# One 512-column matmul for both halves of x under the high weights, in three kinds of slices

### What does this kernel compute?

```python
for i in range(DEPTH):                      # 2 layers
    h = rmsnorm(x, norm_w[i])
    proj = h @ w_in[i]                      # u, s5_gate, z, xbc, dt, q, k, v, att_gate, merge_logits
    y_s5 = s5_mixer(u, ...)                 # diagonal SSM, gelu, GLU
    y_s5 = y_s5 * silu(s5_gate)
    y_ssd = ssd_mixer(z, xbc, dt_raw, ...)
    y_att = window_attention(q, k, v, att_gate, ...)
    branches = einsum('blnw,nwd->blnd', stack([y_s5, y_ssd, y_att]), w_branch[i])
    merged = sum(sigmoid(merge_logits) * branches, axis=2)
    x = x + merged @ w_out[i]
```

### What does the change do?

The two halves of x lie side by side for each k, so that the high weights meet both in one matmul of 512 columns; the low weights meet the high half in one of 256 columns. A PSUM bank then holds two partial sums (columns 0 to 255: high weights by low half; 256 to 511: the rest), which are added when they are read. In input and sigmoid slices ScalarE copies the first sum to SBUF and VectorE adds the second; in output slices VectorE adds both one after the other to the old x. The 16 first slices of a layer keep the three matmuls. In the input slices VectorE takes the S5 pieces ahead of the remainder `lo`, and no longer behind it (`gelu_inner` and `gelu` stay behind).

```diff
-        h_hi = sb("h_hi", [P, KT, TOK], F32R)
-        h_lo = sb("h_lo", [P, KT, TOK], F32R)
+        h_both = sb("h_both", [P, KT, 2, TOK], F32R)
+        h_lo, h_hi = h_both[:, :, 0, :], h_both[:, :, 1, :]
...
@@ ScalarE
+            def part(n, done, count, half=ta):
+
+                e.wait_ge(pair_done, done)
+                e.wait_ge(joined, count)
+                W.settle()
+                e.activation(half[:], mm[:, n % 2, 0:256], ACT.Copy).then_inc(lo_part, 1)
...
                     for s in range(8):
+                        part(s, nb[0] + (s + 3), nj + s)
                         hi(nb, s + LEAD)
...
                 for n in range(12):
+                    if n < 8:
+                        part(n, nb[0] + (n + 3), nj + n, t5)
                     hi(nb, n + LEAD)
@@ VectorE
+            def join(out, n, count, order=lambda a: a, half=ta):
+
+                e.wait_ge(lo_part, count)
+                W.settle()
+                tt_(out, order(half[:]), order(mm[:, n % 2, 256:512]), ALU.add).then_inc(joined, 1)
+                e.wait_ge(joined, count + 1)
+                W.settle()
...
                     for s in range(8):
-                        e.wait_ge(pair_done, nb + (s + 3))
-                        tt_(flat(proj[:, bass.ds(I * 8 + (16 + s), 1), :]), mm[:, s % 2, 0:256], rstd[:], ALU.mult).then_inc(in_read, 1)
+                        to = flat(proj[:, bass.ds(I * 8 + (16 + s), 1), :])
+                        join(to, s, nj + (s + 1))
+                        tt_(to, to, rstd[:], ALU.mult).then_inc(in_read, 1)
 
                         if s == 6:
                             out()
-                        lo(nb, s + LEAD)
                         if s == 2:
                             taps()
                             back()
...
                         if s == 4:
                             forth()
                             states()
+                        lo(nb, s + LEAD)
                         if s == 6:
                             gelu_inner()
...
                     if n < 8:
-                        e.wait_ge(pair_done, nb + (n + 3))
-                        LV.mark(tt_(proj[:, SG + n, :], mm[:, n % 2, 0:256], rstd[:], ALU.mult), "sg_out" if n == 7 else f"sg{n}")
+                        join(proj[:, SG + n, :], n, nj + (n + 1), half=t5)
+                        LV.mark(tt_(proj[:, SG + n, :], proj[:, SG + n, :], rstd[:], ALU.mult), "sg_out" if n == 7 else f"sg{n}")
...
@@ VectorE, output slices (the last four alike)
-                        tt_(x_tile, mm[:, j % 2, 0:256], flat(x_old[:, bass.ds(I * 4 + j, 1), :]), ALU.add).then_inc(x_new, 1)
+                        tt_(x_tile, mm[:, j % 2, 0:256], flat(x_old[:, bass.ds(I * 4 + j, 1), :]), ALU.add).then_inc(x_part, 1)
+                        e.wait_ge(x_part, e.snap(L * 16 + I * 4 + (j + 1)))
+                        W.settle()
+                        tt_(x_tile, x_tile, mm[:, j % 2, 256:512], ALU.add).then_inc(x_new, 1)
@@ TensorE, pair
-                    ins = prod3(mm[:, j % 2, 0:256], w_hi[:, j % RAW, w], w_lo[:, j % RAW, w], h_hi[:, k, :], h_lo[:, k, :],
-                                k == 0, k == KT - 1)
+                    if not both:
+                        ins = prod3(mm[:, j % 2, 0:256], w_hi[:, j % RAW, w], w_lo[:, j % RAW, w], h_hi[:, k, :], h_lo[:, k, :],
+                                    k == 0, k == KT - 1)
+                        continue
+                    e.matmul(mm[:, j % 2, :], w_hi[:, j % RAW, w], h_both[:, k].rearrange("p a t -> p (a t)"), start=k == 0, stop=False)
+                    ins = e.matmul(mm[:, j % 2, 256:512], w_lo[:, j % RAW, w], h_hi[:, k, :], start=False, stop=k == KT - 1)
...
@@ TensorE, the 16 first slices of a layer
-                        pair(nb, n, first if n == 0 else None)
+                        pair(nb, n, first if n == 0 else None, both=False)
```

More of the change, by code:

```diff
@@ L36 @@
 N_SG, N_GLU, N_BR, N_OUT, N_LAYER = 96, 104, 108, 132, 148
+N_JOIN = 40
 BRANCHES = (1, 2, 0)
@@ L205, in program @@
         tz = sb("tz", [P, TOK])
-        ta = sb("ta", [P, TOK])
         kcur = sb("kcur", [P, TOK])
@@ L209, in program @@
         gt = sb("gt", [P, 2, WIDE])
+        ta = sb("ta", [P, TOK])
         tA = sb("tA", [P, TOK])
@@ L280, in program @@
         in_read = sem("in_read")
+        lo_part = sem("lo_part")
+        joined = sem("joined")
+        x_part = sem("x_part")
         gate_sum = sem("gate_sum")
@@ L696, in start @@
                 return e.snap(L * N_LAYER + I * g + off), e.snap((L * (N_LAYER // RAW) + I * (g // RAW) + (off // RAW + 1)) * 16)
+            e.sem_inc(joined, 1)
+            def part(n, done, count, half=ta):
[3 more added lines that the diff above has]
+                e.activation(half[:], mm[:, n % 2, 0:256], ACT.Copy).then_inc(lo_part, 1)
             def inv_sqrt(S_, name, out, logs, v, wait):
@@ L788, in _ @@
                     nb = start(L, N_IN, I, 8)
+                    nj = e.snap(L * N_JOIN + I * 8 + 1)
                     W.s5(L, I, 0)
                     for s in range(8):
+                        part(s, nb[0] + (s + 3), nj + s)
                         hi(nb, s + LEAD)
@@ L918, in glu_hi @@
                     LA.mark(e.activation(ys[:, SG + 2 * j:SG + 2 * j + 2, :], proj[:, 2 * j:2 * j + 2, :], ACT.Copy), f"glu_hi{j}")
+                nj = e.snap(L * N_JOIN + 33)
                 for n in range(12):
+                    if n < 8:
+                        part(n, nb[0] + (n + 3), nj + n, t5)
                     hi(nb, n + LEAD)
@@ L1353, in _ @@
                     nb = e.snap(L * N_LAYER + N_IN + I * 8)
+                    nj = e.snap(L * N_JOIN + I * 8)
                     W.s5(L, I, 0)
@@ L1493, in _ @@
                 nb = e.snap(L * N_LAYER + N_SG)
+                nj = e.snap(L * N_JOIN + 32)
                 def ssd_lo(q):
@@ L1607, in _ @@
                     e.wait_ge(pair_done, nb + (j + 3))
-                    tt_(proj[:, 12 + j, :], mm[:, j % 2, 0:256], x_old[:, 12 + j, :], ALU.add).then_inc(x_new, 1)
+                    tt_(proj[:, 12 + j, :], mm[:, j % 2, 0:256], x_old[:, 12 + j, :], ALU.add).then_inc(x_part, 1)
+                    e.wait_ge(x_part, made + (13 + j))
+                    W.settle()
+                    tt_(proj[:, 12 + j, :], proj[:, 12 + j, :], mm[:, j % 2, 256:512], ALU.add).then_inc(x_new, 1)
                     e.wait_ge(x_new, made + (13 + j))
@@ L1632, in prod3, with pair @@
                 return e.matmul(out, whi, xhi, start=False, stop=stop)
-            def pair(nb, j, before=None, after=None):
+            def pair(nb, j, before=None, after=None, both=True):
                 e.wait_ge(lo_done, nb + (j + 1 + RAW))
```

### What did one profiled run look like?

The page is one execution under the profiler, slowest core; times in us unless marked ns, Lnnn a source line. Parts: engine busy times, 40 slices in busy tenths (PEclk is TensorE's granted clock), DMA queues, the critical chain, the costliest instruction groups (busy, mean ns, idle before and its releaser), DMA issues.

```text
span 1970.7 us, 38606 instructions
## 1 busy us (share of the span) xinstructions
PE 1914.7 (97%) x13680; PEld 1706.1 (87%) x13680; DVE 1335.0 (68%) x1733; ACT 953.2 (48%) x1164; POOL 519.0 (26%) x578
## 2 busy tenths in 40 slices
PE   5999999999999999999999999999999999999998
PEld 5999999777777799889999999997777778988898
DVE  6957656777776658666578566667776866676656
ACT  5334333666656554333444344455656565543334
POOL 4215444152342000002312353424241410000033
PEclk9999999999999999999999999999999999999999
DMA  6445555545454447666554555555545454566656
GB/s 259 166 161 206 181 184 189 174 161 190 153 172 166 152 168 256 229 233 211 198 176 168 196 184 178 180 198 174 169 159 173 154 173 171 182 260 234 229 192 207
DMA packets 79444, 372.82 MB, mean 189 GB/s; under 512 B 20560, under 2 KB 27216, under 8 KB 40528
## 3 DMA queue, kind: packets, MB, share of 16 engines
q1 hardware_dynamic: 76560, 359.99, 52.5%
q0 software_dynamic: 1088, 6.80, 0.9%
q10 hardware_dynamic: 1696, 4.72, 0.6%
HBM read 351.80 MB, written 21.76 MB: 190 GB/s over the span
## 4 chain that ended last, share of the span: by engine, by line
PE 83%; DVE 7%; issue 4%; DMA 3%; POOL 1%; ACT 1%; SPq 1%; DVEq 0%; POOLq 0%; ACTq 0%
PE mm L1673 13%; PE mm L1675 13%; PE mm L1674 13%; PE mm L1630 12%; PE mm L1632 12%; PE mm L1631 12%; DMA raw<-in_stream 2%; DVE w_lo L1005 2%; PE by L1836 1%; PE b L1827 1%; PE b L1772 1%; PE b L1848 1%; PE b L1847 1%; POOL ssum L498 1%; DVE qh L1009 1%
## 5 line engine op out<-in xcount | busy, mean ns | idle before, releaser
L691 ACT ACTIVATE w_hi<-raw 128x2048 fp32r<-128x2048 f32 x299 | 571.7, 1913 | 695.8 <-DMA raw<-in_stream 686.3
L1005 DVE TENSOR_TENSOR w_lo<-raw,w_hi 128x2048 fp32r<-128x2048 f32 x299 | 695.9, 2328 | 231.2 <-ACT w_hi L691 222.2
L1630 PE MATMUL mm<-h_lo,w_hi 128*128 128x256 f32 x2240 | 645.6, 288 | 29.6 <-DVE w_lo L1005 15.0
L1632 PE MATMUL mm<-h_hi,w_hi 128*128 128x256 f32 x2240 | 638.6, 285 | 0.0
L1631 PE MATMUL mm<-h_hi,w_lo 128*128 128x256 f32 x2240 | 638.6, 285 | 0.0
L1630 PEld LDWEIGHTS mm<-h_lo,w_hi 128*128 128x128 f32 x2240 | 434.7, 194 | 34.6 <-issue 25.3
L1631 PEld LDWEIGHTS mm<-h_hi,w_lo 128*128 128x128 f32 x2240 | 434.8, 194 | 1.4 <-issue 1.0
L1632 PEld LDWEIGHTS mm<-h_hi,w_hi 128*128 128x128 f32 x2240 | 434.5, 194 | 0.0
L1673 PE MATMUL mm<-w_lo,h_hi 128*128 128x512 f32 x768 | 317.8, 414 | 0.0
L1675 PE MATMUL mm<-w_hi,h_lo 128*128 128x512 f32 x768 | 301.3, 392 | 0.0
L1674 PE MATMUL mm<-w_hi,h_hi 128*128 128x512 f32 x768 | 300.0, 391 | 0.0
(11 more groups left out here) (313 smaller groups left out, 2280.1 us busy)
## 6 DMA issues: line engine op xcount, KB each, us to landing
raw<-in_stream SPq DMA_DIRECT2D x300, 1024.0 KB, 4.8
gscr<-gt SPq DMA_DIRECT2D x48, 256.0 KB, 6.0
gin<-gscr SPq DMA_DIRECT2D x24, 512.0 KB, 5.7
bd<-in_bdense SPq DMA_DIRECT2D x16, 384.0 KB, 5.3
lam<-lscr SPq DMA_DIRECT2D x128, 32.0 KB, 2.7
x_old<-out POOLq DMA_DIRECT2D x2, 2048.0 KB, 9.3
out<-proj ACTq DMA_DIRECT2D x8, 512.0 KB, 6.4
proj<-in_x SPq DMA_DIRECT2D x4, 512.0 KB, 8.5
```

The lines of the kernel that those rows point to most:

```text
L691: e.activation(w_hi[:, j % RAW, :], raw[:, j % RAW, :], ACT.Copy).then_inc(hi_done, 1)
L1005: e.tensor_tensor(w_lo[:, j % RAW, :], raw[:, j % RAW, :], w_hi[:, j % RAW, :].bitcast(F32), ALU.subtract).then_inc(lo_done, 1)
L1630: e.matmul(out, whi, xlo, start=start, stop=False)
L1632: return e.matmul(out, whi, xhi, start=False, stop=stop)
```

### How fast was the old version?

| what | before |
|---|---|
| median of 3 runs | 1973.13 us |
| lowest | 1972.01 us |
| the profiled execution | 1972.46 us, span 1970.7 us |
| TensorE matmul busy | 1914.7 us (97%), 13680 matmuls |
| VectorE busy | 1335.0 us (68%) |
| ScalarE busy | 953.2 us (48%) |
| GpSimd busy | 519.0 us (26%) |
| mean granted clock of TensorE | 0.993 |

### What was expected?

The prediction took TensorE to bound the changed stages, through the step from one matmul to the next. From 1973 us it took 18 for shorter steps and added 2 for VectorE's second addition: 1957 us, 8 times in 10 between 1942 and 1972.

### Did it help?

Change in run time: -0.35%.

| | before | after |
|---|---|---|
| median | 1972.57 us | 1964.84 us |
| lowest | 1971.4 us | 1963.38 us |
| span of the profiled execution | 1970.7 us | 1962.0 us |

The ratio is 0.9965, 95% interval 0.9952 to 0.9978: 7 us faster, clear of noise, and far from 2%. Inside the forecast range (1942 to 1972 us), but a little under half of the gain that was forecast (1957 us). On another chip the changed kernel was timed once more: 1966.15 us, ratio 0.9962 (0.9949 to 0.9974).

The account below looks back on a forecast made before the run.

Parts of the forecast that it names:

- TensorE bounds the changed slices, so its step is what counts: Changed stages: TensorE is busy 97% of the span, matmuls follow without a gap, so the step between matmuls sets the time.
- the verdict (within 2%): Whole kernel: time within 2% of before, chance 0.88; faster by over 2% 0.07, slower by over 2% 0.05.
- A step of 0.23 + 0.12 = 0.35 us, 18 us in all: Input, sigmoid and output slices: a k step falls from 0.36 to 0.35 us; 1792 steps give 18 us less.
- Matmuls of the high weights would need one weight load less, and this could give up to 36 us: Changed slices: if hidden weight loads hold part of each step, 0.34 us a step is possible and the gain 36 us.
- Extra work of VectorE and ScalarE is absorbed, with about 2 us at the ends: Changed slices: buffers read ahead absorb the added copy and addition; only layer ends and kernel end cost about 2 us.
- The strongest way to the other side: Slices around S5 steps: ScalarE's in-order queue and table loads cost 3 us in 16 passes, 48 lost against 16 gained, 2005 us.
- The S5 pieces, taken as at most 2.2 us a slice: VectorE's work per slice: S5 pieces at most about 2.2 us, within 5.5 to 6 us in the fullest slices.

### Why was the prediction half right?

**The measured outcome and its main cause.** The kernel became 7.7 us faster (1972.57 to 1964.84) because a k step of the changed slices (one 128 x 128 block of weights) went from 0.360 to 0.353 us, 12.6 us over all stages with changed slices, and 3.8 us of it were lost again in the untouched GLU slices behind them. With the changed kernel's order of VectorE's work, but the old three matmuls, the kernel took 1976.8 us, 12 more than as changed; with the new matmuls and a single read per slice (one partial sum left out) it took 1957.0, 8 less than as changed. So the matmuls give 12 us and the split read takes 8. The few us that remain would be VectorE's new order, which was not run alone.

**TensorE bounds the changed slices, so its step is what counts: right.** It was busy 97% of the span before and after, and the direction and the verdict (within 2%) came out so.

**A step of 0.23 + 0.12 = 0.35 us, 18 us in all: mis-sized.** The term measured 12.6 us (12 by the usual step, some more in the 14 slices that ran at 0.3467 us, less the longer waits of the first input passes). The two rates were read from rows in which all matmuls had the same width. Put in turn, the pair takes 0.3533 us in most slices, not 0.35; against 0.360 that is 0.0067 a step and 1792 x 0.0067 = 12 us. With the same matmuls grouped by width the step was 0.348 us (0.229 + 0.119), so it was not the rounding of the two rates that failed, which to the third digit would have promised 21 us; it was the sum itself: in turn the pair costs 0.005 us more. With 12 and 4 in place of 18 and 2, the prediction's own sum gives 1973 - 12 + 4 = 1965 us. The Trainium skill (TensorE: Matmul & The Clock Gate, "Back-to-back issue gap") says that in a stream of weight loads and matmuls the spacing is set by both together. The traces show that order matters at equal work (0.348 against 0.353 us); that the weight load is what binds in the alternation, no run here shows.

**Matmuls of the high weights would need one weight load less, and this could give up to 36 us: no.** A load lasted 194 ns in the profile before, and a step with one load less became 7 ns shorter: nearly all of it was hidden already. Only 14 slices of 112 came near, at 0.3467 us.

**Extra work of VectorE and ScalarE is absorbed, with about 2 us at the ends: failed.** It took twice that in the kernel as changed, and elsewhere: not at the layer ends but in the GLU slices, 1.8 and 2.0 us. The prediction counted how far the product banks and the weights run ahead in the changed slices. There it was right but for the first input pass of a layer, where TensorE waited 3.2 us for VectorE's read, against 2.6 with a single read. It did not follow what else hangs on VectorE behind these slices. In the last sigmoid slices VectorE also does the SSD norm, the gates' transfer waits for the norm, and the next weights are queued behind that transfer. The split read made this chain 2.5 us late. The late weights held back their high part on ScalarE and, behind it, ScalarE's tanh of the gate products, and TensorE waited 1.5 us in each layer for the product bank that this tanh reads; it has no wait in these slices before the change, nor with a single read. That the split read is the cause is shown: with it and the old matmuls the GLU slices take 24.2 and 24.5 us, without it and with the new matmuls 22.8. That it would help to make the high part ahead of the copy of the first partial sum was my reading; with the two exchanged the GLU slices took 25.4 us, and the reading falls. Whether the hop over ScalarE or VectorE's second operation makes the chain late was not tried apart. ScalarE is then busy with the norm's logarithm and exponential, with a table load of 1.28 us between them; the Trainium skill (ScalarE: Activation LUTs, "What ACT_TABLE_LOAD costs") puts the load at about 1283 ns, and the trace agrees.

**The strongest way to the other side, VectorE and ScalarE late in the S5 slices by 3 us in 16 passes, 2005 us: did not happen, but it was near.** It was held off by the other half of the change. With the remainder ahead of the S5 pieces again, as before the change, and all else new, TensorE waited 20.6 us for the S5 state in 8 passes and the kernel took 1988.5 us, slower than before the change. The new order belonged to the change, and the prediction gave it no number; beside the split read it was worth about 23 us, three times the net gain. The S5 pieces, taken as at most 2.2 us a slice, lasted up to 4.6 us there, from 227.8 to 232.4 us.

**What stays open.** Of the 8 us between the split and the single read 3.4 are the GLU slices and 1.2 the longer waits in the first input passes. Most of the rest is seen in the traces as stretches in which TensorE's granted clock falls to 0.50, each of which costs about 1.6 us: the slice behind the 3.16 us wait took 7.23 us instead of 5.65. What decides whether such a wait is followed by a fall was not tried, so this part may be luck of single executions; one fall more or less also makes the 2 us by which gate stages differ.

### What carries over to other kernels?

When a gain is a small difference between two rates, measure the instructions in the pattern in which they will run; the sum of two pure rows, however exact, leaves out what the mixture costs. When work is added to an engine off the critical path, average load says little: follow each chain that leaves it (here a norm, a transfer, the weights queued behind it, and the tanh behind these) also in the stages that the change doesn't touch. An engine that has been given more work needs its queue put in the order of the deadlines; here that was worth more than the change it served. When two experiments differ from the kernel before in the same third thing, compare them with the changed kernel, which has it too.

### What did the runs show of the hardware?

The same alternating pair of matmuls runs at two rates at the same granted clock (1.00 in both stretches below): 0.3533 us a k step in most slices and 0.3467 us in some, steady through a slice and often through those that follow, and changing behind other matmuls, a wait or a fall of the granted clock. Two input slices of the changed kernel in the timeline of TensorE, in the faster rate,

```profile
162.73 0.39 PE L1681 MATMUL mm<-h_both,w_hi 128*128 128x512 f32 x1
...
163.77 0.39 PE L1681 MATMUL mm<-h_both,w_hi 128*128 128x512 f32 x1
```

and in the slower:

```profile
181.83 0.40 PE L1681 MATMUL mm<-h_both,w_hi 128*128 128x512 f32 x1
...
182.89 0.40 PE L1681 MATMUL mm<-h_both,w_hi 128*128 128x512 f32 x1
```

Three steps take 1.04 us in the one and 1.06 in the other. About one slice in eight ran at the faster rate in the changed kernel, and nearly half of them with VectorE's old order, where TensorE was interrupted by waits. What sets the rate wasn't tried. If all slices ran at the faster one, the kernel would be some 10 us faster (98 of 112 slices x 16 x 0.0066 us), an estimate from these rows.

The granted clock of TensorE fell from 2.4 to 1.2 GHz (1.00 to 0.50) behind some waits and not behind others of about the same length. In the first input pass of a layer a fall followed a wait of 2.80 us before the change and one of 3.16 us after it; none followed a wait of 3.25 us later in the same execution as the 3.16. In the stretch at 0.50 a k step took 0.64 us, against 0.3533.
